# Eleven context rows of the expert gather moved into the latent group norm

## The edit

Rows 126 to 137 are gathered into the four slots that are free before the group norm ends, so their gathers need not wait for it; rows 125 to 135 are worked on inside the latent group norm: two after the first sum, three after the variance, three between the gated tiles 2 and 3, three after the last. Row 128 is the first that needs the GELU, so ScalarE's GELU moves from behind the four spectrum tiles to ahead of the norm's square root. The rows ahead of the score stage go from 8 to 2.

```diff
@@ -74,14 +74,14 @@
 NPART = NKEY // QI
 ROWS = (GT - 1) * 2 * SLOTS
 CR, EXTRA = 4, 3
-WIDE_FROM, WIDE_TO = 126, 238
+NARROW_FROM, WIDE_FROM, WIDE_TO = 126, 138, 238
 
 
 def context_slots():
 
     slots, last, uses, out = 2 * CR, {}, {}, []
     for n in range(2 * SLOTS):
-        k = n % (CR + EXTRA) if n < WIDE_FROM else (n - WIDE_FROM) % slots if n < WIDE_TO else (n - WIDE_TO) % CR
+        k = n % (CR + EXTRA) if n < NARROW_FROM else (n - NARROW_FROM) % CR if n < WIDE_FROM else (n - WIDE_FROM) % slots if n < WIDE_TO else (n - WIDE_TO) % CR
         out.append((k, last.get(k), uses.get(k, 0) + 1))
         last[k], uses[k] = n, uses.get(k, 0) + 1
     return out, [uses[k] for k in range(CR, slots)]
@@ -110,7 +110,7 @@
 N2_TILES = (3, 4, 1, 2)
 OUT_ORDER = [(t, 0) for t in range(1, NT)] + [(t, 1) for t in N2_TILES]
 UNIT_ROWS = {**{l: 2 if l in (0, 1, 7, 10) else 1 for l in range(13)}, 13: 3, 15: 1}
-ROWS_THEN = 8
+ROWS_THEN = 2
 ROUND = 1.5 * 2.0 ** 23
 TWO_PI = (6.28125, 2 * math.pi - 6.28125)
 PI_IN = 3.1415925
@@ -475,7 +475,7 @@
             sp.wait_ge(S("ld_hy"), 3 * 16)
 
             sp.wait_ge(S("unit_ok"), len(UNITS))
-            sp.wait_ge(S("c_used"), WIDE_FROM - 1)
+            sp.wait_ge(S("c_used"), NARROW_FROM - 1)
             sp.dma_start(g2, a["rwkv_g2"][0]).then_inc(S("ld_g2"), 16)
             sp.dma_start(ftab, a["ftab"]).then_inc(S("ld_tab"), 16)
 
@@ -1456,12 +1456,12 @@
                     own.do(A(gfs[o][:, :, k, :], ps[:, b:b + 2, :], ACT.Copy), S("hg_ok"))
                     ng += 1
                     if o == 0 and k == 0:
+                        act.wait_ge(S("c_used"), SLOTS)
+                        A(dots_c, dots_c, ACT.Gelu).then_inc(S("gelu_ok"), 1)
                         act.wait_ge(S("sq_mean"), 6)
                         own.do(A(KK[:, 0, 0:NLT * HEADS], KK[:, 0, 0:NLT * HEADS], ACT.Sqrt), S("root_ok"))
                 if o == 0:
                     mix_out()
-                    act.wait_ge(S("c_used"), SLOTS)
-                    A(dots_c, dots_c, ACT.Gelu).then_inc(S("gelu_ok"), 1)
             act.wait_ge(S("hy_ok"), 2 + 2 * NLT)
             tile_square(1)
             act.wait_ge(S("gate_mm"), 2)
@@ -1829,6 +1829,11 @@
                 mask(n, 0)
                 mask(n, 1)
 
+            def rows_c(k):
+
+                for _ in range(k):
+                    next(crow, None)
+
             def group_norm(lo, hi):
 
                 Yh = Y[:, lo:hi, :].rearrange("p t (h j) -> p (t h) j", j=HD)
@@ -1838,11 +1843,15 @@
                 mu, var = vec["gn_mu"][:, 0:TH], KK[:, 0, 0:TH]
                 bc = lambda v: v.unsqueeze(2).to_broadcast([P, TH, HD])
                 chain(V.tensor_reduce(mu, Yh, AX.X, ALU.add))
+                if lo:
+                    rows_c(2)
                 chain(V.tensor_scalar(mu, mu, 1.0 / HD, None, ALU.mult))
                 chain(V.tensor_tensor(Yh, Yh, bc(mu), ALU.subtract))
                 chain(V.tensor_tensor(Kh, Yh, Yh, ALU.mult))
                 chain(V.tensor_reduce(mu, Kh, AX.X, ALU.add))
                 own.do(V.tensor_scalar(var, mu, 1.0 / HD, GN_EPS, ALU.mult, ALU.add), S("sq_mean"))
+                if lo:
+                    rows_c(3)
                 dve.wait_ge(S("root_ok"), (4 if lo == 0 else 6))
                 chain(V.reciprocal(mu, var))
                 chain(V.tensor_tensor(Yh, Yh, bc(mu), ALU.mult))
@@ -1861,6 +1870,10 @@
                 for t in range(lo, hi):
                     dve.wait_ge(S("g_mm"), t + 1)
                     own.do(V.tensor_tensor(Y[:, t, :], Y[:, t, :], ps[:, t % 2, :], ALU.mult), S("gm_ok"))
+                    if t == 2:
+                        rows_c(3)
+                if lo:
+                    rows_c(3)
 
             def norm2_rows(part, tiles):
 
@@ -2040,7 +2053,7 @@
                     dve.wait_ge(c_here[k], 16 * use)
                     if c >= 2:
                         dve.wait_ge(S("c_used"), c - 1)
-                    slot, dst = (gring_u if c < WIDE_FROM else gring_c)[k], acc_c[c % 2]
+                    slot, dst = (gring_u if c < NARROW_FROM else gring_c)[k], acc_c[c % 2]
                     if e == 0:
                         m = V.scalar_tensor_tensor(junk_c[c % 2], slot, 1.0, h2_c, ALU.mult, ALU.mult, accum_out=dots_c[:, m:m + 1])
                     elif m < 2:
@@ -2123,11 +2136,6 @@
                         pass
                     route_sub(ts_c, tsum_c, "top_sub")
 
-            def rows_c(k):
-
-                for _ in range(k):
-                    next(crow, None)
-
             own.settle()
             nf, nu, ni = 2, 2, 2
             for j in range(NLT):
@@ -2412,9 +2420,9 @@
                 k, prev, use = C_SLOTS[n]
                 if prev is not None:
                     pool.wait_ge(S("c_used"), prev + 1)
-                if n == WIDE_FROM:
+                if n == WIDE_FROM + CR:
                     pool.wait_ge(S("gm_ok"), NT)
-                pool.indirect_dma_start((gring_u if n < WIDE_FROM else gring_c)[k], None, a[("peer_u", "peer_v")[e]][0],
+                pool.indirect_dma_start((gring_u if n < NARROW_FROM else gring_c)[k], None, a[("peer_u", "peer_v")[e]][0],
                                         bass.IndirectOffsetOnAxis(ap=ids_c[:, m:m + 1], axis=0)).then_inc(c_here[k], 16)
 
             pool.wait_ge(S("h2T_ok"), NLT * KD)
```

## What the kernel has to compute

```python
mu = jnp.mean(y_sum, -1, keepdims=True)                      # per head of 64
var = jnp.mean(jnp.square(y_sum - mu), -1, keepdims=True)
yn = ((y_sum - mu) * lax.rsqrt(var + GN_EPS)).reshape(B, L, D_RWKV)
yn = yn * p['rwkv_ln_w'][l] + p['rwkv_ln_b'][l]
out = (yn + bonus.reshape(B, L, D_RWKV)) * g
...
act = jax.nn.gelu(jnp.einsum('cd,ced->ce', xc, u_tab[ic]), approximate=False) * gc
return jnp.einsum('ce,ced->cd', act, v_tab[ic])
```

## The kernel as it stood

| what | value |
|---|---|
| time, median of 3 | 2450.01 us |
| profiled execution: time, span | 2443.55 us, 2441.4 us |
| TensorE, VectorE, ScalarE, GpSimd busy | 91%, 72%, 19%, 40% of the span |
| the chain that ended last, by engine | TensorE 58%, VectorE 14%, DMA 13%, issue 6%, GpSimd 5%, ScalarE 3% |
| a context row of table u (L2045), of table v (L2049), mean on VectorE | 1.22 us, 1.28 us |
| gathers of a row, from issue to landing, median of all | 11.1 us (u), 11.3 us (v) |
| last stretch of a gather where it lies on the chain, 787 to 867 us | 5.80, 6.25 and 6.71 us |

### Its profile

How to read it: one execution, slowest core, us unless ns; L and a number is a source line. 1 busy time by engine, 2 the same in 40 slices (tenths; PEclk the granted TensorE clock), 3 DMA queues, 4 the chain that set the end, 5 groups by cost and what they waited for, 6 DMA issues and landing times.

```text
span 2441.4 us, 44099 instructions
## 1 busy us (share of the span) xinstructions
PE 2230.4 (91%) x18266; PEld 1553.2 (64%) x18266; DVE 1751.6 (72%) x3451; ACT 472.2 (19%) x1014; POOL 968.0 (40%) x775
## 2 busy tenths in 40 slices
PE   6999979687788879999997999999999999998997
PEld 3555547476677744445886777767776677775664
DVE  2121264266788966988898877898999888876867
ACT  3111234134344311012222110000001000000101
POOL 0000000001466623656200056666657777764652
PEclk9999989789898979999995799999999999999999
DMA  8341120511677746889820289999999999999997
GB/s 335 134 172 69 67 89 3 177 40 46 208 257 241 246 164 249 336 333 355 325 88 18 70 316 373 386 381 403 409 369 394 409 409 409 404 395 411 409 409 294
DMA packets 163936, 647.03 MB, mean 265 GB/s; under 512 B 21062, under 2 KB 21958, under 8 KB 158298
## 3 DMA queue, kind: packets, MB, share of 16 engines
q0 software_dynamic: 110592, 402.70, 43.3%
q1 hardware_dynamic: 53146, 241.52, 25.8%
HBM read 635.50 MB, written 8.65 MB: 264 GB/s over the span
## 4 chain that ended last, share of the span: by engine, by line
PE 58%; DVE 14%; DMA 13%; issue 6%; POOL 5%; ACT 3%; SPq 0%; DVEq 0%; POOLq 0%; ACTq 0%
DMA arena<-in_peer_v,arena 9%; PE ps L1159 9%; PE ps L1170 8%; PE ps L617 7%; PE ps L1181 5%; PE ps L1135 5%; POOL arena L2429 2%; DMA arena<-in_peer_u,arena 2%; PE ps L1037 2%; PE ps L1069 2%; PE ps L1108 2%; PE ps L1080 2%; DVE arena L2250 2%; POOL arena L2417 2%; PE ps L621 2%
## 5 line engine op out<-in xcount | busy, mean ns | idle before, releaser
L1170 PE MATMUL ps<-arena 128*128 128x512 f32 x1024 | 465.9, 598 | 23.3 <-DVE arena L2289 23.2
L2429 POOL DMA_INDIRECT arena<-in_peer_u,arena x256 | 341.6, 1334 | 345.2 <-DVE arena L2012 190.8
L1159 PE MATMUL ps<-arena 128*128 128x256 f32 x2048 | 476.8, 387 | 0.0
L1159 PEld LDWEIGHTS ps<-arena 128*128 128x128 f32 x2048 | 389.8, 194 | 68.3 <-issue 19.6
L2429 POOL DMA_INDIRECT arena<-in_peer_v,arena x256 | 301.9, 1179 | 201.7 <-DVE arena L2250 142.5
L2250 DVE SCALAR_TENSOR_TENSOR arena<-arena 128x1024 f32<-128x1024 f32 x252 | 315.8, 1282 | 83.5 <-DMA arena<-in_peer_v,arena 82.7
L2417 POOL DMA_INDIRECT arena<-in_peer_u,arena x128 | 169.2, 1322 | 479.5 <-DVE arena L2012 312.8
L1170 PEld LDWEIGHTS ps<-arena 128*128 128x128 f32 x1024 | 194.3, 191 | 223.3 <-issue 216.5
L2245 DVE SCALAR_TENSOR_TENSOR arena<-arena 128x1024 bf16<-128x1024 f32 x256 | 303.6, 1222 | 41.2 <-DMA arena<-in_peer_u,arena 40.7
L1181 PEld LDWEIGHTS ps<-arena 128*128 128x128 bf16 x3072 | 206.4, 156 | 69.3 <-issue 46.7
L1181 PE MATMUL ps<-arena 128*128 128x32 bf16 x3072 | 209.2, 243 | 22.9 <-DVE arena L2282 22.2
(11 more groups left out here) (373 smaller groups left out, 3021.1 us busy)
## 6 DMA issues: line engine op xcount, KB each, us to landing
arena<-in_uT SPq DMA_DIRECT2D x128, 512.0 KB, 6.8
arena<-in_peer_v SPq DMA_DIRECT2D x128, 512.0 KB, 6.8
arena<-in_w_ada SPq DMA_DIRECT2D x12, 2048.0 KB, 12.8
arena<-in_peer_wq SPq DMA_DIRECT2D x12, 2048.0 KB, 9.4
arena<-in_w_in SPq DMA_DIRECT2D x6, 2048.0 KB, 8.2
arena<-in_w_out SPq DMA_DIRECT2D x4, 2048.0 KB, 10.0
arena<-in_peer_u,arena POOLq DMA_INDIRECT x384, 11.1
arena<-in_peer_v,arena POOLq DMA_INDIRECT x384, 11.3
```

Of the source, the lines that this page charges most:

```text
L1159: m = pe.matmul(ps[:, 4 + i % 2, 0:ND], us[i % UB][:, k, :], hTd[:, k, :], start=(k == 0), stop=(k == KD - 1))
L1170: m = pe.matmul(ps[:, 2 * r + c, :], sgel[:, i % SBUFS, P * r:P * r + P], vs[i % VB][:, 512 * c:512 * c + 512], start=(i == 0), stop=(i == ...
L2429: pool.indirect_dma_start(gring[:, n % RING, :], None, a[("peer_u", "peer_v")[e]][0], bass.IndirectOffsetOnAxis(ap=ids[:, t, m:m + 1], axi ...
```

## Timing with the edit

New time over old: 1.0028, so close to no change.

| | kernel before | changed kernel |
|---|---|---|
| time, median of 12 runs each | 2449.39 us | 2454.72 us |
| ratio, with 95% interval | 1 | 1.0028 (1.0015 to 1.0040) |
| profiled execution: span | 2441.4 us | 2457.4 us |
| TensorE, VectorE busy | 2230.4, 1751.6 us | 2235.4, 1752.5 us |
| DMA share of the chain that ended last | 13% | 15% |

The changed kernel is slower by 0.28%, about 5 us. The busy times are the same within 5 us. The two profiled executions are 16 us apart, and not all of that is shown to be the change's: TensorE's first gated matmul begins at 900.06 instead of 898.28 us, and from the first product of the big loop to the end of the span it took 1162.6 instead of 1158.5 us. So the traces are compared stretch by stretch.

What follows compares the result with a forecast made beforehand. TensorE and VectorE were taken as nearly level in the norm, then TensorE as the chain to 1276. The filter tile's delay gave plus 2.5 us, perhaps 0.3 back and a little more lost: 2452.5 us, 8 chances in 10 for 2446.5 to 2459.

Steps and rivals of the forecast that it cites:

- within 0.2%: Whole kernel: time within 0.2% of the kernel before, chance 0.60; faster had 0.12, slower 0.28.
- The norm's last product would end 1.2 us late: Group norm: three rows of 3.6 us go into 2.2 us left of the second hole, ending the last product about 1.2 us later.
- ScalarE's two tables would make the root late, 2 us in all: Group norm: GELU first and two table loads of 1.28 us put the root at about 914.3 instead of 912.4.
- The rows behind the product would hold the next filter tile back by about 2.5 us: After the last product: two of three rows use slots freed some 2 us before, so the filter tile starts about 2.5 us late.
- a little more lost where the next 24 rows begin with four slots in flight instead of eight: Next 24 rows, behind the norm: fewer slots in flight cost a little more, with no figure given.
- the case that they collide: Third product tile: the 24 rows end late enough to hold up TensorE, slack under 2 us, giving 2458 us; slower overall 0.28.
- Nothing won back: From the next filter tile to 1276: the chain is TensorE almost without a break, so none of the delay is recovered.
- the tail no gain: Tail: taking rows away gains nothing, as VectorE waits 2.17 us there for ScalarE, which follows TensorE's hidden products.
- 0.3 us back in the score stage: Score stage, where the two engines run level: perhaps 0.3 us is regained.

## Review

### Why the range held and the likeliest case did not

The prediction gave 2452.5 us, 2446.5 to 2459, with "within 0.2%" as the likeliest case. The kernel became slower by 0.28% (2449.39 to 2454.72 us). Measured again it took 2460.55 us, 0.46% more than before and above the range: that the range held is in part luck. **The main cause is that the gathers run dry behind the norm.** Rows 126 to 141 take turns in the four slots that are free before the norm ends (the narrow ones), and in GpSimd's program they stand ahead of rows 142 to 145, which go to the four wide slots that the norm sets free. After the norm GpSimd waits 10.1 us, VectorE 9.6 us within the 24 rows that it works on ahead of the convolution's product tiles, and TensorE 3.7 us ahead of its third product tile. The stretch of the four product tiles grows from 27.54 to 34.52 us; the part that is not wait is clock, as the 32 matmuls behind the wait took 17.04 instead of 13.97 us at a granted clock of 0.82. With only the wide slots put first, this stretch is 27.54 us again and the changed kernel, measured beside it, falls from 2460.55 to 2453.8 us. With the three rows behind the norm taken out as well and eight rows gathered or under way, the time is that of the kernel before (2446.39 against 2448.71 us, ratio 0.9997). The kernel before, with its ring narrowed in this way and no row moved, loses 9.2 us in the same four tiles; its whole time rises by 0.65%, of which 4.6 us arise later, at the ring's other end.

Point by point:

- **The norm's last product would end 1.2 us late.** It did not: from the first gated matmul to the transposes behind the last product it took 34.60 us before and 34.67 to 35.30 us after. VectorE's two idle stretches in the norm, 4.46 us ahead of the reciprocal and 4.16 us ahead of the third gated product, took rows worth some 8 us nearly free; the term was at most 0.7 us.
- **ScalarE's two tables would make the root late, 2 us in all.** Loads of 1.28 us each, as priced. But the GELU's load began at 911.86 us, 1.3 us before VectorE had ended the last row that the GELU needs, so one load was hidden. The root was done at 915.05 us, when VectorE had just ended its rows, and the reciprocal followed at 915.20 us without idle time: 15.1 us after the first gated matmul instead of 14.1 us, 1.0 us late. The Trainium skill, "ScalarE: Activation LUTs", section "What ACT_TABLE_LOAD costs", gives about 1.28 us for a load and 1.38 us for a drain with every switch; the load agrees with the rows, and of the drain these rows show nothing, since load, GELU, load and root took 3.2 us in all.
- **The rows behind the product would hold the next filter tile back by about 2.5 us.** The mechanism was right: the two late gathers cost 2.00 and 1.72 us of waiting and the filters began 2.2 us later, counted from the first gated matmul. What was not priced is TensorE's clock: the second filter pair took 6.55 instead of 3.70 us at a granted clock of 0.54. Part of it came back in the second spectra, whose matmuls took 29.20 instead of 30.80 us, so up to the first product tile 3.4 us were lost in that trace. With the rows behind taken out the clock fell in one variant (0.61) and not in two others; this part is not settled.
- **"... a little more lost where the next 24 rows begin with four slots in flight instead of eight."** This is the step that failed, by its size. The prediction had named the four slots, and TensorE's slack of under 2 us, and put the case that they collide among the unlikely ones, at 2458 us. They collided in both traces of the changed kernel: 7.0 and 2.8 us in the four product tiles. "Eight" was not quite so either: in the trace before, seven rows were gathered or under way when the 24 rows began. Read from that trace, the collision could have been expected: there the 24 rows end at 985.6 us, 1.5 us after the first product tile, with waits of 6.14 and 2.97 us for gathers, so little more delay was left.
- **Nothing won back, the tail no gain, 0.3 us back in the score stage.** The traces agree: from the first inverse product to the big loop it took 278.16 us before and 277.85 us after, and VectorE's wait at the end grew from 2.17 to 4.20 us.

Two of these errors worked against each other: the norm was over-priced by 0.5 to 1.1 us, the run-dry under-priced by more.

### What to carry to other kernels

When work is put into an engine's idle time, look at what feeds that work, not only at the time that is free: here the holes held the rows nearly for free, and the loss came from the ring that the rows passed through. One in-order issuer with two sets of slots should be given first those that are free, since the first blocked gather holds back all behind it. A ring that is entered at another slot is also left at another slot: here four rows in the narrow slots at the start left the last rows with gathers four instead of eight rows ahead, which cost up to 4.6 us far from the change. And where a stream of rows ends just before another engine needs its consumer (1.6 us here: VectorE ended the first tile's arithmetic at 989.38 us, and TensorE's third tile began at about 991 us), a change that delays the stream by more is charged for the rest.

### What the runs showed of the hardware that was not expected

- No trace shows the DMA time lost in the gap made up. While GpSimd waited, DMA moved 76 GB/s; then three loads of SyncE (3 MB, 2 MB and 0.25 MB, issued at 952.0 to 952.9 us) and the gathers came together at a DMA share of 0.97, and one gather's stretch on the chain was 16.41 us, against 6.25 us for the gather on the chain at 934.6 us, ahead of those loads. The loads themselves are not the change's: in the kernel before they are issued at 945.2 to 946.0 us, and the row gathered at 946.57 us could be used 12.7 us later. What the change took away is rows gathered ahead of them, seven before and four after. In the Trainium skill, "Trainium Kernel Development and Optimization", section "Key Constraints", the DMAs issued from SyncE, ScalarE and GpSimd all run on the same 16 DMA engines and interleave; the 16.41 us agree with that.
- TensorE's granted clock fell in the short filter matmuls in some executions (0.54, 0.61, 0.63 and 0.66 from the second filter pair, in one case from the first, to the second spectra) and in others not before the second spectra, with the same program around it. It moves 1 to 3 us between neighbouring stretches, so a single stretch should not be read for its last microsecond.
- Executions differ by 8 us and more ahead of any changed instruction: the same VectorE instruction of the scan, with the same work ahead of it in all traces, began between 392.2 and 400.7 us. The spans of two single profiles say little about a change of 5 us.
